# The transpose of a triangular inverse, made on VectorE instead of TensorE, in a chunked RWKV-7 scan

## The chip, the cores and the metric

One core of one Trainium2 chip runs the whole program: one encoder layer over two sequences of 1024 and 256 tokens. The metric is the device time of one launch in microseconds (us), the median of several runs. Before the change it is 2909.15 us (three runs, 2907.29 to 2909.81).

## The reference, cut to what matters

The layer is RMSNorm, an input projection, two mixers side by side (differential attention, and a bidirectional RWKV-7 scan), an output projection, an expert-choice layer of 16 experts and a final RMSNorm. The change touches the scan alone. For each of 8 heads of size 64 and for each direction the reference steps through the tokens:

```
def step(S, inp):
    r_t, w_t, k_t, v_t, a_t, b_t = inp
    Sa = jnp.einsum('bhij,bhj->bhi', S, a_t)
    S = S * w_t[:, :, None, :] + Sa[..., None] * b_t[:, :, None, :] + v_t[..., None] * k_t[:, :, None, :]
    y = jnp.einsum('bhij,bhj->bhi', S, r_t)
    return S, y
```

The kernel does this in chunks of 64 tokens. Inside a chunk the feedback through `Sa` becomes a linear system: for every chunk, head and direction a 64x64 matrix, one plus a strictly triangular A, has to be inverted, and the transpose of the inverse is what the later products use.

## The kernel before, in words

The scan is one block of the program, lines 835 to 1123. It makes 10 steps (`NG`), each of two chunks for both directions (`d` = 0 forward, 1 backward). Two heads share the 128 partitions, 64 each, so that a tile of one direction is 128x512: 8 items (`NI`) of 64 columns. Each engine has its own instruction stream, written out by hand, and streams meet only at semaphores; the order within a stream is the order of the program. PSUM banks 0 to 3 belong to direction 0, banks 4 to 7 to direction 1.

One step runs like this.

- **Pairs** (L889 to L898). TensorE multiplies `bt`, then `kt`, with `ar`; each product fills two banks of a direction. VectorE masks the first with `causal` into `bm`, the second into `km` (`mask_pairs`, L1050). From the `bm` pairs it also cuts the first level of A (L1060), adds the unit matrix (L1063) and so has `invT`, the transposed inverse of 2x2 blocks.
- **First transpose** (L899 to L903). TensorE turns `invT` by a product with the unit matrix, ScalarE copies the result to `inv` (L980).
- **Levels** 1 to 5 (`LEVELS` 2, 4, 8, 16, 32). Level l joins inverted blocks of m = `LEVELS[l]` to blocks of 2m. GpSimd has cut the level's part of A from `bm` into `alv` (L865, ten operations a step, direction 0 level 1, direction 1 level 1, direction 0 levels 2 to 5, direction 1 levels 2 to 5). TensorE multiplies `alv` with half of the columns of `inv` (the "ax" block, L904 to L911), ScalarE copies it to `prod` (L984), TensorE multiplies again (the "xax" block, L922 to L931): once for the update of `inv`, levels 1 to 4 only (L929), and once for that of `invT` (L930). VectorE adds the two to their halves (L1076, L1078) and releases the next level. Both directions take turns: ax 0, ax 1, xax 0, xax 1. At levels 2 to 4 TensorE also transposes one token tile of each direction between ax and xax (L912 to L921, "token turns"; ScalarE copies them at L988), and VectorE computes a part of the next step's `rates` after each direction's add (L1081).
- **State** (L932 to L959). With `invT` of the last level, TensorE computes outputs and the new state for the two chunks one after the other; VectorE meanwhile prepares the next step (`running`, `blocks`).

Every product here has fp32 operands and appears in the trace as two matmul records. A product of `heads` or `turned` is two, one for each 64 partitions.

Of the kernel before, what the change touches and what calls it, by code (L numbers as in the profile page):

```python
# [22 lines left out]
C = 64  # L23
# [30 lines left out]
def build(nc, tokens, gains, sub_g, w_in, lam_qk, par, w2, a2, g2, w_out, w_router,  # L54
# [3 lines left out]
    ALU = mybir.AluOpType  # L58
# [8 lines left out]
    with ExitStack() as ctx:  # L67
# [72 lines left out]
        def sem(name):  # L140
            sems[name] = ctx.enter_context(nc.semaphore(name))
            return sems[name]
# [645 lines left out]
        bd_ready = [sem(f"bd_ready{d}") for d in range(2)]  # L788
        pairs_psum = [sem(f"pairs_psum{d}") for d in range(2)]
        masks_ready = [sem(f"masks_ready{d}") for d in range(2)]  # L790
        first_psum = [sem(f"first_psum{d}") for d in range(2)]
        lvl_masked = [sem(f"lvl_masked{d}") for d in range(2)]
        tok_psum = [sem(f"tok_psum{d}") for d in range(2)]
        tok_read = [sem(f"tok_read{d}") for d in range(2)]
# [40 lines left out]
        with nc.Block() as block:  # L835
# [19 lines left out]
            @block.gpsimd  # L855
            def _(pool):
                pool.memset(prod_a.rearrange("p l a b -> p (l a b)"), 0.0)
                pool.memset(prod_b.rearrange("p l a b -> p (l a b)"), 0.0)
                pool.memset(yacc.rearrange("p a b -> p (a b)"), 0.0).then_inc(zeroed, 1)
                for g in range(NG):  # L860
                    for levels in ((1,), range(2, NL + 1)):
                        for d in range(2):
                            pool.wait_ge(masks_ready[d], 3 * g + 2)
                            for l in levels:
                                pool.tensor_tensor(alv[d][:, l - 1], bm[d][:, :, 0],  # L865
                                                   lvl[:, d, l:l + 1, :].broadcast_to([P, NI, C]),
                                                   ALU.mult).then_inc(lvl_masked[d], 1)

            @block.tensor
            def _(pe):  # L870
# [16 lines left out]
                def step(g):  # L887
                    par = g % 2
                    for b, x in ((0, bt), (2, kt)):  # L889
                        for d in range(2):  # L890
# [5 lines left out]
                                ins = heads(at_bank(d, b + i // 4, i % 4, 2 * C), x[d][:, i],  # L896
                                            ar[d][par][:, i].rearrange("p a b -> p (a b)"))
                            ins.then_inc(pairs_psum[d], 1)  # L898
                    for d in range(2):  # L899
                        pe.wait_ge(masks_ready[d], 3 * g + 2)  # L900
                        for i in range(NI):
                            ins = turned(at_bank(d, 0, i), invT[d][:, i])
                        ins.then_inc(first_psum[d], 1)  # L903
                    for l in range(1, NL + 1):  # L904
                        for d in range(2):
                            pe.wait_ge(inv_ready[d], NL * g + l)
                            pe.wait_ge(lvl_masked[d], NL * g + l)
                            for i in range(NI):
                                ins = heads(packed(at_bank(d, 0, i, C // 2), l), alv[d][:, l - 1, i],
                                            half_of(inv[d][:, i], l, d == 1))  # L910
                            ins.then_inc(ax_psum[d], 1)  # L911
                        for dt, q in TOKENS.get(l, ()):  # L912
                            if q == 0:
                                pe.wait_ge(masks_ready[dt], 3 * g + 3)
                                pe.wait_ge(vb_in[dt], 16 * g + 16)
                            else:
                                pe.wait_ge(tok_read[dt], NTOK * g + q)
                            x = (vb, bt, kt)[q][dt]
                            for i in range(NI):
                                ins = turned(at_bank(dt, 3, i), x[:, i])  # L920
                            ins.then_inc(tok_psum[dt], 1)  # L921
                        for d in range(2):  # L922
                            pe.wait_ge(prod_ready[d], NPR * g + l)
                            if l == 1:
                                pe.wait_ge(masks_ready[d], 3 * g + 3)
                            for i in range(NI):
                                x = prod(d, l)[:, i]
                                if l < NL:
                                    heads(packed(at_bank(d, 1, i, C // 2), l), invT[d][:, i], half_of(x, l, d == 1))  # L929
                                ins = heads(packed(at_bank(d, 2, i, C // 2), l), x, half_of(invT[d][:, i], l, d == 0))  # L930
                            ins.then_inc(xax_psum[d], 1)  # L931
                    for c in range(2):  # L932
                        for d in range(2):
# [30 lines left out]
            @block.scalar  # L964
            def _(act):
                def decays(g, d):
                    cum, exc = ext[d][:, 0], cin[d][:, 3]
                    act.wait_ge(cum_ready[d], g + 1)
                    for slot, src, sign in (((1, exc, 1), (2, cum, -1)) if d == 0 else ((1, exc, -1), (2, exc, 1))):
                        act.activation(ext[d][:, slot], src, ACT.Exp, scale=sign * DECAY)  # L970
                    act.activation(eb[:, g % 2, d, :].unsqueeze(2),
                                   cum.rearrange("p (a b) -> p a b", b=C)[:, :, C - 1:C],
                                   ACT.Exp, scale=DECAY)
                    act.drain()
                    act.activation(cum, cum, ACT.Exp, scale=(DECAY if d == 0 else -DECAY)).then_inc(exp_ready[d], 1)

                def step(g):
                    for d in range(2):
                        act.wait_ge(first_psum[d], g + 1)
                        act.copy(flat(inv[d]), bank(4 * d)).then_inc(inv_ready[d], 1)  # L980
                    for l in range(1, NL + 1):
                        for d in range(2):
                            act.wait_ge(ax_psum[d], NL * g + l)
                            act.copy(half_of(flat(prod(d, l)), l, d == 1),  # L984
                                     packed(bank(4 * d, W // 2), l)).then_inc(prod_ready[d], 1)
                        for dt, q in TOKENS.get(l, ()):
                            act.wait_ge(tok_psum[dt], NTOK * g + q + 1)
                            act.copy(flat((tokv, tokb, tokk)[q][dt]),  # L988
                                     bank(4 * dt + 3)).then_inc(tok_read[dt], 1)
                    for c in range(2):  # L990
                        for d in range(2):
                            act.wait_ge(g_psum[d], 2 * g + c + 1)
                            act.copy(flat(gu[d]), bank(4 * d + 3, RT * C)).then_inc(prod_ready[d], 1)
                        for d in range(2):
                            act.wait_ge(u_psum[d], 2 * g + c + 1)
                            act.copy(flat(gu[d]), bank(4 * d, RT * C)).then_inc(prod_ready[d], 1)
                        if c == 0 and g + 1 < NG:
                            for d in range(2):
                                decays(g + 1, d)

                for d in range(2):
                    decays(0, d)
                act.wait_ge(zeroed, 1)
                for g in range(NG):
                    step(g)

            @block.vector
            def _(v):
# [47 lines left out]
                def step(g):  # L1056
                    more = g + 1 < NG
                    for d in range(2):
                        v.wait_ge(pairs_psum[d], 2 * g + 1)
                        v.tensor_tensor(inv[d], pair_banks(d, 0).rearrange("p (a w b) -> p a w b", w=2, b=C)[:, :, 0],  # L1060
                                        lvl[:, d, 0:1, :].broadcast_to([P, NI, C]), ALU.mult)
                        v.drain()
                        v.tensor_tensor(invT[d], inv[d], ident2[:, :].unsqueeze(1).broadcast_to([P, NI, C]),  # L1063
                                        ALU.add)
                        v.drain().then_inc(masks_ready[d], 1)
                    for d in range(2):
                        mask_pairs(d, bm, 0)
                    for d in range(2):
                        v.wait_ge(pairs_psum[d], 2 * g + 2)
                        mask_pairs(d, km, 2)  # L1070
                    for l in range(1, NL + 1):
                        for d in range(2):
                            v.wait_ge(xax_psum[d], NL * g + l)
                            if l < NL:
                                x = half_of(flat(inv[d]), l, d == 1)
                                v.tensor_tensor(x, x, packed(bank(4 * d + 1, W // 2), l), ALU.add)  # L1076
                            x = half_of(flat(invT[d]), l, d == 0)
                            v.tensor_tensor(x, x, packed(bank(4 * d + 2, W // 2), l), ALU.add)  # L1078
                            v.drain().then_inc(inv_ready[d] if l < NL else invT_final[d], 1)
                            if more and 2 <= l <= 4:  # L1080
                                rates(g + 1, d, l - 2)  # L1081
                    for c in range(2):
# [849 lines left out]
```

## Time and profile before

| | |
|---|---|
| median of three runs | 2909.15 us |
| profiled execution, from its first to its last instruction (the span) | 2908.7 us |
| the scan's ten steps, from the first to the last (L1060 at 716.0, last L1096 at 1292) | about 576 us |
| busy share of the span: PE, DVE, ACT, POOL | 92%, 66%, 48%, 10% |
| granted clock of TensorE, mean over the span | 0.959 |

The profiled execution has no time beside its span; it lies 0.45 us under the median of the runs and within their range. PE is TensorE, DVE VectorE, ACT ScalarE, POOL GpSimd. A busy share over the whole span mixes stages with different limits: what the scan is worth has to be read inside the scan. Blocks of the program do not overlap, so that time taken from the scan's block moves everything behind it.

### The profile page before, as it was taken

What the parts mean: (1) busy time and instruction counts of PE and PEld (TensorE: products, weight loads), DVE (VectorE), ACT (ScalarE), POOL (GpSimd) and SP (SyncE); (2) the same over time, 40 slices, a digit from 0 to 9 for tenths busy, and PEclk for the clock granted to TensorE, in tenths of its full rate; (3) what the DMA queues carried; (4) which work ended last, traced back from release to release, by engine and by line L of the source; (5) the groups of instructions that cost most, each with busy time, mean ns of one, the idle gap of its engine ahead of it and who ended that gap; (6) DMA issues with size and microseconds to landing.
All of it is one profiled execution on the core that took longest, in us unless ns stands there. A gap on an engine that the chain in (4) does not pass through costs nothing. (4 is left out here: it accounts for less than half of the span.)

```text
span 2908.7 us, 90329 instructions
## 1 busy us (share of the span) xinstructions
PE 2672.2 (92%) x39296; PEld 2128.5 (73%) x39296; DVE 1926.5 (66%) x3170; ACT 1408.9 (48%) x2125; POOL 297.7 (10%) x251
## 2 busy tenths in 40 slices
PE   5999988996999999997946999999999999999994
PEld 3455544665999999984526888888888888888882
DVE  4244147886555555634258888898888888899872
ACT  3211145774222222222224676667667667667753
POOL 0000000002211221113200010000000110000100
PEclk8999998997999999997977999999999999999997
DMA  3113125003212221125317999999999999999974
GB/s 124 40 43 124 55 101 213 1 1 80 55 48 55 76 55 48 47 84 187 117 58 281 328 320 322 330 338 321 323 331 328 320 326 321 324 346 321 318 263 161
DMA packets 283495, 547.81 MB, mean 188 GB/s; under 512 B 13376, under 2 KB 97088, under 8 KB 283168
## 3 DMA queue, kind: packets, MB, share of 16 engines
q1 hardware_dynamic: 274320, 508.63, 50.1%
q0 software_dynamic: 8848, 34.08, 4.5%
q8 instruction: 295, 4.83, 0.7%
q14 instruction: 32, 0.26, 0.0%
HBM read 490.24 MB, written 52.43 MB: 187 GB/s over the span
## 5 line engine op out<-in xcount | busy, mean ns | idle before, releaser
L1738 DVE SCALAR_TENSOR_TENSOR arena<-arena 128x1024 f16<-128x1024 f32 x768 | 898.2, 1219 | 49.6 <-ACT arena L1683 42.2
L1635 PE MATMUL ps<-arena 128*128 128x160 f16 x12288 | 857.4, 233 | 7.3 <-DVE arena L1773 4.2
L1635 PEld LDWEIGHTS ps<-arena 128*128 128x128 f16 x12288 | 853.8, 98 | 11.0 <-DVE arena L1773 4.6
L1683 ACT ACTIVATE arena<-arena 128x1024 f16<-128x1024 f32 x768 | 760.1, 1049 | 90.8 <-PE ps L1663 90.4
L879 PE MATMUL ps<-arena 64*64 64x32 f32 (+2 forms) x14080 | 500.9, 224 | 22.7 <-DVEq L1044 21.4
L879 PEld LDWEIGHTS ps<-arena 64*64 64x64 f32 x14080 | 481.7, 135 | 28.7 <-DVEq L1044 21.6
L1653 PE MATMUL ps<-arena 128*128 128x512 f16 x1536 | 342.6, 379 | 0.0
L387 PE MATMUL ps<-arena 128*128 128x512 f16 (+1 forms) x1584 | 285.7, 344 | 0.7 <-ACT arena L236 0.7
L1653 PEld LDWEIGHTS ps<-arena 128*128 128x128 f16 x1536 | 145.1, 98 | 176.9 <-DVE arena L1738 6.3
L387 PEld LDWEIGHTS ps<-arena 128*128 128x128 f16 x1584 | 154.9, 98 | 131.8 <-ACT arena L236 1.2
L1704 ACT ACTIVATE arena<-ps 128x160 f32<-128x160 f32 x256 | 77.8, 304 | 258.0 <-PE ps L1635 257.8
L865 POOL TENSOR_TENSOR arena<-arena,lvl 128x512 f32<-128x512 f32 x100 | 123.8, 1277 | 429.0 <-DVEq L1054 428.2
L1076 DVE TENSOR_TENSOR arena<-arena,ps 128x256 f32<-128x256 f32 x80 | 33.7, 421 | 183.2 <-PE ps L879 183.2
L1766 DVE SCALAR_TENSOR_TENSOR arena<-ps,arena 128x160 f32<-128x160 f32 x256 | 82.0, 320 | 102.6 <-ACT arena L1704 101.0
L305 DVE SCALAR_TENSOR_TENSOR arena<-arena 128x1024 f16<-128x1024 f32 x22 | 26.9, 1225 | 181.2 <-ACT arena L241 181.2
L984 ACT COPY arena<-ps 128x256 f32<-128x256 f32 x100 | 37.7, 377 | 203.2 <-PE ps L879 203.2
L241 ACT ACTIVATE arena<-arena 128x1024 f16<-128x1024 f32 x22 | 23.1, 1055 | 217.5 <-PE ps L387 217.5
L1385 PE MATMUL ps<-arena 128*128 128x512 f16 x480 | 108.9, 385 | 13.6 <-POOL arena L1375 13.6
L1585 POOL TENSOR_TENSOR carry<-carry 1x1 f32<-1x1 f32 x16 | 2.9, 183 | 1086.3 <-ACT arena L1721 1086.3
L652 ACT ACTIVATE arena<-arena 128x1024 f32<-128x1024 f32 (+1 forms) x80 | 81.6, 1020 | 44.5 <-DVE arena L702 44.4
L602 PE MATMUL ps<-arena 64*128 64x512 f32 (+1 forms) x288 | 89.3, 635 | 13.3 <-PEq L434 8.6
L1385 PEld LDWEIGHTS ps<-arena 128*128 128x128 f16 x480 | 47.5, 100 | 68.4 <-issue 17.3
(227 smaller groups left out, 2770.2 us busy)
## 6 DMA issues: line engine op xcount, KB each, us to landing
arena<-w_gate SPq DMA_DIRECT2D x128, 1024.0 KB, 6.3
arena<-w_up SPq DMA_DIRECT2D x128, 1024.0 KB, 6.4
arena<-w_down SPq DMA_DIRECT2D x128, 1024.0 KB, 6.9
arena<-feat SPq DMA_DIRECT2D x120, 256.0 KB, 4.6
feat<-arena SPq DMA_DIRECT2D x20, 640.0 KB, 3.0
arena<-w_in SPq DMA_DIRECT2D x21, 512.0 KB, 3.9
arena<-tokens SPq DMA_DIRECT2D x20, 512.0 KB, 4.0
feat<-arena POOLq DMA_DIRECT2D x1, 7680.0 KB, 22.8
```

The source lines that it names most:

```text
L387: ins = pe.matmul(ps[:, b * 2048 + o:b * 2048 + o + c], wb2[:, b, w, k * P:(k + 1) * P], hT2[:, x, k, o:o + c], start=(k == 0 and n == 0), ...
L602: ins = pe.matmul(ps[:, m * T0 + o:m * T0 + o + w], qk[rows, h, t0 + i * P:t0 + (i + 1) * P], qk[rows, HEADS_A + h, t0 + o:t0 + o + w], st ...
L652: act.activation(sc[:, u % 2, m, 0:n], sc[:, u % 2, m, 0:n], ACT.Exp, bias=srow[:, u % NR, m:m + 1], accum_out=srow[:, u % NR, 2 + m:3 + m ...
L865: pool.tensor_tensor(alv[d][:, l - 1], bm[d][:, :, 0], lvl[:, d, l:l + 1, :].broadcast_to([P, NI, C]), ALU.mult).then_inc(lvl_masked[d], 1)
L879: ins = pe.matmul(out[h], lhsT[h], rhs[h], start=start, stop=stop)
L1385: ins = pe.matmul(bank(2 * b + half), ot2[:, b, x, k], wo2[:, k, w, half * 512:(half + 1) * 512], start=(k == 0 and n == 0), stop=(k == KD ...
L1635: ins = pe.matmul(ps[:, o:o + SLOTS], part(4 * c + 2 * w + k // 4, pw) [:, k % 4, f * P:(f + 1) * P], xT2[:, px, k], start=(k == 0 and i = ...
L1653: pe.matmul(bank(2 + half), hid2[:, px, n, 0:CAP0], part(k, pw)[:, f, half * 512:(half + 1) * 512], start=first, stop=last)
L1683: act.activation(split[k % SPLIT][:, q * PW:(q + 1) * PW], ring[k % RING][:, q * PW:(q + 1) * PW], ACT.Copy, scale=W_SCALE).then_inc(w_hi, 1)
L1704: act.activation(sil[:, n % 2], ps[:, (n % 2) * 512:(n % 2) * 512 + SLOTS], ACT.Silu, scale=1.0 / W_SCALE).then_inc(silu_ready, 1)
L1738: v.scalar_tensor_tensor(split[k % SPLIT][:, WCH + q * PW:WCH + (q + 1) * PW], ring[k % RING][:, q * PW:(q + 1) * PW], W_SCALE, split[k % ...
L1766: v.scalar_tensor_tensor(h32[:, n % 2], ps[:, (n % 2) * 512 + SLOTS:(n % 2) * 512 + 2 * SLOTS], 1.0 / W_SCALE, sil[:, n % 2], ALU.mult, AL ...
```

## The change

The diff drops the first transpose on TensorE and its copy on ScalarE, and the product for `inv` at levels 1 to 4 with its add. In their place VectorE makes `inv` from `invT` with `v.transpose`, which transposes each 32x32 block of its 128x512 operand in place of that block: once after the first level and once after each of levels 1 to 4. It also moves the masking of `bm` ahead of the first level, direction by direction, and renumbers `masks_ready` (2 a step instead of 3). The product for `invT` now writes bank 1 instead of bank 2.

```
# TensorE
-                    for d in range(2):
-                        pe.wait_ge(masks_ready[d], 3 * g + 2)
-                        for i in range(NI):
-                            ins = turned(at_bank(d, 0, i), invT[d][:, i])
-                        ins.then_inc(first_psum[d], 1)
...
                             pe.wait_ge(prod_ready[d], NPR * g + l)
-                            if l == 1:
-                                pe.wait_ge(masks_ready[d], 3 * g + 3)
                             for i in range(NI):
                                 x = prod(d, l)[:, i]
-                                if l < NL:
-                                    heads(packed(at_bank(d, 1, i, C // 2), l), invT[d][:, i], half_of(x, l, d == 1))
-                                ins = heads(packed(at_bank(d, 2, i, C // 2), l), x, half_of(invT[d][:, i], l, d == 0))
+                                ins = heads(packed(at_bank(d, 1, i, C // 2), l), x, half_of(invT[d][:, i], l, d == 0))
# ScalarE
-                    for d in range(2):
-                        act.wait_ge(first_psum[d], g + 1)
-                        act.copy(flat(inv[d]), bank(4 * d)).then_inc(inv_ready[d], 1)
# VectorE
                     for d in range(2):
                         v.wait_ge(pairs_psum[d], 2 * g + 1)
+                        mask_pairs(d, bm, 0)
                         v.tensor_tensor(inv[d], pair_banks(d, 0).rearrange("p (a w b) -> p a w b", w=2, b=C)[:, :, 0],
                                         lvl[:, d, 0:1, :].broadcast_to([P, NI, C]), ALU.mult)
                         v.drain()
                         v.tensor_tensor(invT[d], inv[d], ident2[:, :].unsqueeze(1).broadcast_to([P, NI, C]),
                                         ALU.add)
-                        v.drain().then_inc(masks_ready[d], 1)
-                    for d in range(2):
-                        mask_pairs(d, bm, 0)
+                        v.drain()
+                        v.transpose(flat(inv[d]), flat(invT[d])).then_inc(inv_ready[d], 1)
...
                             v.wait_ge(xax_psum[d], NL * g + l)
+                            x = half_of(flat(invT[d]), l, d == 0)
+                            v.tensor_tensor(x, x, packed(bank(4 * d + 1, W // 2), l), ALU.add)
                             if l < NL:
-                                x = half_of(flat(inv[d]), l, d == 1)
-                                v.tensor_tensor(x, x, packed(bank(4 * d + 1, W // 2), l), ALU.add)
-                            x = half_of(flat(invT[d]), l, d == 0)
-                            v.tensor_tensor(x, x, packed(bank(4 * d + 2, W // 2), l), ALU.add)
-                            v.drain().then_inc(inv_ready[d] if l < NL else invT_final[d], 1)
+                                v.drain()
+                                v.transpose(flat(inv[d]), flat(invT[d])).then_inc(inv_ready[d], 1)
+                            else:
+                                v.drain().then_inc(invT_final[d], 1)
```

GpSimd's wait becomes `masks_ready[d] >= 2 * g + 1`, that of the token turns `2 * g + 2`.

## Rows read from the trace of the kernel before

**Rows 1.** Busy time by stretch, one step: PE, PEld, DVE, ACT, POOL, then granted clock.
```profile
831.80:889.40 57.60, 57.05 (x1802) 56.43 (x1800) 32.55 (x61) 15.00 (x34) 12.38 (x10) 1.00 0.22 59
```
**Rows 2.** Waits in the ten steps: who, for whom, us in total, times, longest.
```profile
DVE arena L1076 <- PE ps L879: 183.2, 80, 5.0
```
**Rows 3.** Timeline of VectorE, one step: start, duration (us), line, operation, [idle before].
```profile
831.83 0.69 DVE L1060 TENSOR_TENSOR arena<-ps,lvl 128x512 f32<-128x512 f32 x1 [0.41 <-PE ps L879]
832.60 0.69 DVE L1063 TENSOR_TENSOR arena<-arena,ident 128x512 f32<-128x512 f32 x1
...
835.16 5.26 DVE L1051 TENSOR_TENSOR arena<-ps,causal 128x1024 f32<-128x1024 f32 x4
...
850.32 0.42 DVE L1076 TENSOR_TENSOR arena<-arena,ps 128x256 f32<-128x256 f32 x1 [4.99 <-PE ps L879]
...
851.18 0.69 DVE L1024 TENSOR_TENSOR arena<-arena 128x512 f32<-128x512 f32 x1
852.18 0.42 DVE L1076 TENSOR_TENSOR arena<-arena,ps 128x256 f32<-128x256 f32 x1 [0.30 <-PE ps L879]
...
857.92 0.42 DVE L1076 TENSOR_TENSOR arena<-arena,ps 128x256 f32<-128x256 f32 x1 [4.17 <-PE ps L879]
...
860.12 0.41 DVE L1078 TENSOR_TENSOR arena<-arena,ps 128x256 f32<-128x256 f32 x1
...
865.52 0.42 DVE L1076 TENSOR_TENSOR arena<-arena,ps 128x256 f32<-128x256 f32 x1 [4.17 <-PE ps L879]
...
870.33 0.42 DVE L1078 TENSOR_TENSOR arena<-arena,ps 128x256 f32<-128x256 f32 x1 [1.37 <-PE ps L879]
871.26 0.42 DVE L1078 TENSOR_TENSOR arena<-arena,ps 128x256 f32<-128x256 f32 x1 [0.51 <-PE ps L879]
...
880.44 0.69 DVE L1038 SCALAR_TENSOR_TENSOR arena<-arena 128x512 f32<-128x512 f32 x1
881.04 0.68 DVE L1039 TENSOR_TENSOR arena<-arena 128x512 f32<-128x512 f32 x1
...
889.17 0.69 DVE L1060 TENSOR_TENSOR arena<-ps,lvl 128x512 f32<-128x512 f32 x1 [0.41 <-PE ps L879]
```
**Rows 4.** Timeline of ScalarE, the same step.
```profile
838.00 0.59 ACT L980 COPY arena<-ps 128x512 f32<-128x512 f32 x1 [12.21 <-PE ps L884]
...
846.58 0.37 ACT L984 COPY arena<-ps 128x256 f32<-128x256 f32 x1 [0.70 <-PE ps L879]
...
848.48 0.59 ACT L988 COPY arena<-ps 128x512 f32<-128x512 f32 x1 [0.35 <-PE ps L884]
...
861.79 0.37 ACT L984 COPY arena<-ps 128x256 f32<-128x256 f32 x1 [0.70 <-PE ps L879]
```
**Rows 5.** Timeline of GpSimd, the same step.
```profile
836.49 12.45 POOL L865 TENSOR_TENSOR arena<-arena,lvl 128x512 f32<-128x512 f32 x10 [45.15 <-DVEq L1054]
```
**Rows 6.** Groups by line and form: xcount, busy us, mean ns of one, idle before.
```profile
L1015 DVE TENSOR_TENSOR_SCAN arena<-restart,arena 128x512 f32<-128x512 f32 x20 | 24.4, 1221 | 10.3 <-DMA arena<-feat 9.2
L1051 DVE TENSOR_TENSOR arena<-ps,causal 128x1024 f32<-128x1024 f32 x40 | 49.0, 1225 | 4.8
L1063 DVE TENSOR_TENSOR arena<-arena,ident 128x512 f32<-128x512 f32 x20 | 13.8, 692 | 1.6
L334 DVE TENSOR_SCALAR arena<-arena,small 128x1024 f32 x14 | 10.5, 753 | 3.8 <-issue 3.8
L334 DVE TENSOR_SCALAR arena<-arena,small 128x256 f32 x14 | 4.9, 347 | 0.0
```
**Rows 7.** Busy time by stretch, after the scan: columns as in rows 1.
```profile
1300.00:1320.00 20.00, 16.91 (x145) 12.96 (x144) 12.06 (x11) 8.26 (x10) 4.59 (x2) 0.91 1.02 411
```

More of the change, by code:

```diff
@@ L790, in build @@
         masks_ready = [sem(f"masks_ready{d}") for d in range(2)]
-        first_psum = [sem(f"first_psum{d}") for d in range(2)]
         lvl_masked = [sem(f"lvl_masked{d}") for d in range(2)]
@@ L862, in _ @@
                         for d in range(2):
-                            pool.wait_ge(masks_ready[d], 3 * g + 2)
+                            pool.wait_ge(masks_ready[d], 2 * g + 1)
                             for l in levels:
@@ L913, in step @@
                             if q == 0:
-                                pe.wait_ge(masks_ready[dt], 3 * g + 3)
+                                pe.wait_ge(masks_ready[dt], 2 * g + 2)
                                 pe.wait_ge(vb_in[dt], 16 * g + 16)
```

## The prediction

> **What bounds the kernel now.** I read the busy time by stretch first: in one step of the scan (57.6 us) PE is busy 57.05 us at a granted clock of 1.00, DVE 32.55, ACT 15.00, POOL 12.38 [rows 1]. PE looks like the bound. The waits agree: at L1076 VectorE waits for PE 183.2 us in 80 waits [rows 2]. But a busy PE can still be held back by a chain, so I read one step's timeline and measured distances between the instructions that wait for PE, which need no modelled end of a matmul:
> - One block of 16 fp32 products for one direction (32 records) takes 0.93 us: at level 5 the two xax blocks release their adds at 870.33 and 871.26 [rows 3]. That is 0.029 us a record. The doubled xax block of levels 1 to 4 takes 1.86 (850.32 to 852.18).
> - The token turns take 846.58 to 848.48, 1.90 for both directions [rows 4].
> - From the end of an add (860.12 + 0.41 = 860.53) [rows 3] to the ScalarE copy behind the ax block that it released (861.79) [rows 4] is 1.26. Without 0.93 of block, 0.33 remains for the two hand-overs. So direction 1 is late by a little already: VectorE's chain stands just behind PE.
> - A clean level (2 to 3, 3 to 4) takes 850.32 to 857.92 to 865.52, 7.60 each; level 4 to 5 takes 865.52 to 870.33, 4.81 [rows 3].
>
> **What is removed.** Per step 32 products of the first transpose and 4 x 32 of the update of `inv`: 160 products, 320 records x 0.029 = 9.3 us of PE, 93 us over ten steps. If nothing else were late, that would be the gain. ACT's two copies of 0.59 (838.00, [rows 4]) and DVE's add of 0.42 at L1076 go too; ACT is idle 12.2 us before that copy, so they count only in the chain.
>
> **What is added.** Ten transposes a step, 128x512 fp32, SBUF to SBUF, on VectorE. The trace has none, so their price T is bounded by operations of VectorE on fp32. Below: one source, SBUF, costs 753 ns for 1024 columns and 347 for 256 [rows 6], by the slope 347 + 256 x 0.53 = 0.48 us for 512. Above: the running scan, 1.22 us for the same 512 columns [rows 6]. Between them stands the plain add of two operands in SBUF, the same shape and type, at 0.69 [rows 6]: one column per step of the engine. I take T = 0.69: it lies nearer that than two columns or half a column per step.
>
> The Trainium skill ("VectorE: DVE Perf Modes", The three transpose paths) gives 311 ns for a 128x128 bf16 transpose on VectorE; an estimate from it, with the slope of a column per 0.96 GHz cycle that the page's tables use, is 0.71 us, and the sum would be 2878.1 by it. No transpose of VectorE is in this trace to compare.
>
> **Levels 2 to 4, worked out.** Time 0 is the start of direction 0's add. Its 0.42 and a drain (832.60 - 831.83 - 0.69 = 0.08 [rows 3]) put the transpose at 0.50, its end at 1.19. An operation without a drain behind it lets the next start 0.08 before its end (881.04 - 880.44 = 0.60 for 0.69 [rows 3]): `rates` (0.69) starts at 1.11. Direction 1's add stands behind both on VectorE's stream: 1.72, though PE has its block ready at 0.93. Its transpose runs 2.22 to 2.91. The ax block behind it releases ScalarE 1.26 later, at 4.17; token turns 1.90, 6.07; xax of direction 0 0.93: **7.00** where 7.60 was. Gain 0.60, twice. The cover is gone here: the second product's 0.93 hid VectorE's work for the other direction, and what is late next is VectorE's line of add, transpose, rates, add, transpose.
>
> Level 4 to 5 has no token turns: 4.17 + 0.93 = 5.10 where 4.81 was: a loss of 0.29, since level 5 never had the second product.
>
> **The start of a step.** Time 0 is the start of VectorE's first operation (831.83). Now it is the mask of `bm`, direction 0: 1.225 [rows 6]; four in 5.26 [rows 3] make a distance of 1.345 with its drain and signal. Then L1060 at 1.35, L1063 at 2.12, transpose 2.89 to 3.58. Direction 1: mask 3.49, L1060 4.84, L1063 5.61, transpose 6.38 to 7.07. PE has finished the `km` pairs earlier (before, the copy behind the first transpose came at 6.17 [rows 4]), so direction 0 is not late; direction 1's ax releases ScalarE at 7.07 + 1.26 = 8.33 and xax 0 is done at 9.26. VectorE meanwhile masks `km`: 6.99 and 8.33, so the add of level 1 starts at 9.68; transpose 10.18 to 10.87; direction 1's add 10.79, transpose 11.29 to 11.98; ScalarE could be released at 13.24. GpSimd is later still: its first operation starts 836.49 - 835.16 = 1.33 after a mask's start [rows 3, 5]. Direction 1's first can start at 3.49 + 1.33 = 4.82 and its level 2 is the sixth from there at 1.245 each (12.45 / 10 [rows 5]): 12.29, so that ScalarE is released at 12.29 + 1.26 = 13.55. Before that was at 846.58 - 831.83 = 14.75. Then 1.90 + 0.93 bring direction 0's add of level 2 to 16.38, before 850.32 - 831.83 = 18.49: gain 2.11.
>
> **Sum.** 2.11 + 2 x 0.60 - 0.29 = 3.02 us a step. The state part behind it keeps its order, its products and its waits and moves as it stands; the loads of the next step (issued behind the blocks of the step before) have landed long before and nothing new is queued on SP. Ten steps: 30.2. The last step has no rates, so direction 1's add comes 0.61 earlier at three levels: 1.8. In all 32.0 us. Against the profiled execution's own 2908.7 (0.45 under the runs' median): **2876.7 us**.
>
> What T is worth: each 0.1 us of it costs 0.2 at each of three levels (two transposes in line), and at the start 0.1 as long as GpSimd is the later one (0.31 of room), 0.4 beyond. At 0.48 the time is 2862.0, at 0.95 it is 2899.6, and at T = 1.04 nothing is left.
>
> Two more bounds. GpSimd's masks ran beside VectorE operations with an operand in PSUM; now four operations with all operands in SBUF (three transposes and L1063 of direction 1) lie in the stretch before direction 1's level 2. I take no cost; if GpSimd stood still during them, 4 x 0.69 = 2.8 a step. And the granted clock: PE now pauses twice a level.
>
> In the trace, a stretch with PE busy 16.91 of 20 us had a granted clock of 0.91 between its two levels of 1.2 and 2.4 GHz [rows 7], where the gapless scan has 1.00 [rows 1]. The Trainium skill ("TensorE: Matmul & The Clock Gate", A second HAM failure mode) has a rule against this change: short idle times between groups of matmuls can set the clock swinging between its levels, and the throughput suffers.
>
> **The rivals.**
> - **Two steps of the engine per column (slower).** Place: VectorE's line in every level. If T is the scan's 1.22, 0.53 more: 3 x 1.06 at the levels and 4 x 0.53 - 0.31 = 1.81 at the start, 4.99 a step against 3.02: 10 x 1.97 - 1.8 = 17.9 slower, **2926.6**. It decides from T = 1.04. For it: fp32 through an array that regroups lanes may need two passes. Against: every plain fp32 operation here goes at a column per step or faster. 11%.
> - **PE is the only bound.** All 93 us come: **2816**. For it: PE's 57.05 of 57.6. Against: the 0.33 of hand-over already shows in direction 1's ax blocks. 5%.
> - **GpSimd held.** 2.8 of the 3.02 go: 2908.7 - 2.2 - 1.8 = **2904.7**. 6%.
> - **The clock swings.** With 0.91 granted, 18% of the scan at half clock; of some 540 us that adds 9%, 49 us, against 32 gained: **2926**. For it [rows 7]; against: there single pauses are longer than a microsecond, here about half a microsecond to 0.8. 4%. By the page's rule this would be the outcome; the trace so far shows no swing in the scan.
> - That it doesn't do what it says: up to level 4 the inverse is made of blocks of at most 32, so a 32x32 block transpose is the whole transpose. No chance given.
>
> **How the numbers follow.** My sum, with T between 0.48 and 0.95: 74%. The measurement of this kernel can't tell less than 0.2% (5.8 us) from no change. Faster: 74 + 5 = 79%; within: the GpSimd case, 6%; slower: 11 + 4 = 15%. The range reaches from T = 0.48 with a little more (2858) to T = 0.95 (2900); the case of the full 93 us, the two slower cases and the held GpSimd stay outside.
>
> **What would show it.** VectorE's group for the transpose has ten per step and a mean near 0.69; a mean above 1.04 makes me wrong. The add of direction 1 starts 1.72 behind that of direction 0 at levels 2 to 4, and PE waits for VectorE at both ax blocks. A level takes 7.0, level 4 to 5 5.1. At level 2 PE waits for GpSimd in direction 1. A step takes some 54.3 us and the granted clock stays at 1.00. Levels near 5.7 us would mean that PE alone is the bound.

## The result and the profile after

The changed kernel takes 2926.26 us (median of 4 runs, 2923.36 to 2928.77), the kernel before in the same comparison 2908.22. The ratio is 1.0062, 95% interval 1.0047 to 1.0076: slower by about 18 us, where 32 us less were forecast. The profiled execution has a span of 2927.0 us and a mean granted clock of 0.935 (before 0.959).

The transposes cost what they were expected to. Groups of VectorE by line (count, busy us, mean ns, idle before); L1051 is now the add of the unit matrix, L1054 and L1065 are the transposes:

```profile
L1065 DVE STREAM_TRANSPOSE arena<-arena 128x512 f32<-128x512 f32 x80 | 56.9, 711 | 6.2
L1051 DVE TENSOR_TENSOR arena<-arena,ident 128x512 f32<-128x512 f32 x20 | 20.4, 1021 | 1.9 <-issue 0.4
L1054 DVE STREAM_TRANSPOSE arena<-arena 128x512 f32<-128x512 f32 x20 | 14.2, 711 | 1.6
```

The chain through the levels is there too. VectorE's timeline of one step (start, duration, line), from the mask of `bm` at 839.97:

```profile
839.97 1.23 DVE L1038 TENSOR_TENSOR arena<-ps,causal 128x1024 f32<-128x1024 f32 x1 [0.41 <-PE ps L878]
...
842.09 1.03 DVE L1051 TENSOR_TENSOR arena<-arena,ident 128x512 f32<-128x512 f32 x1
...
846.25 0.69 DVE L1051 TENSOR_TENSOR arena<-arena,ident 128x512 f32<-128x512 f32 x1 [0.42 <-issue]
...
860.13 0.42 DVE L1062 TENSOR_TENSOR arena<-arena,ps 128x256 f32<-128x256 f32 x1 [6.48 <-PE ps L878]
...
861.84 0.41 DVE L1062 TENSOR_TENSOR arena<-arena,ps 128x256 f32<-128x256 f32 x1
...
867.05 0.42 DVE L1062 TENSOR_TENSOR arena<-arena,ps 128x256 f32<-128x256 f32 x1 [3.45 <-PE ps L878]
...
873.98 0.42 DVE L1062 TENSOR_TENSOR arena<-arena,ps 128x256 f32<-128x256 f32 x1 [3.45 <-PE ps L878]
...
879.03 0.42 DVE L1062 TENSOR_TENSOR arena<-arena,ps 128x256 f32<-128x256 f32 x1 [1.58 <-PE ps L878]
...
899.42 1.22 DVE L1038 TENSOR_TENSOR arena<-ps,causal 128x1024 f32<-128x1024 f32 x1 [0.40 <-PE ps L878]
```

A level takes 6.92 (860.13 to 867.05) and 6.93, where [rows 3] had 7.60; level 4 to 5 takes 5.05, before 4.81. But the add of level 2 comes at 860.13 - 839.97 = 20.16 us of the step, before at 18.49, and from level 5's add to the next step's first operation (899.42) it is 20.39, before 889.17 - 870.33 = 18.84. The step shown takes 59.45. The other steps of this trace, each from first mask to first mask, take 57.98 to 65.35 (mean 60.41, before 57.77). From VectorE's first operation of the scan to its first one behind it, the scan takes 603.3 us instead of 579.3. That is 24.1 us more; the program behind the scan is 5.9 us shorter (1607.5 against 1613.4), so that only some 18 us are left of it.

The same step by stretch shows why (columns as in [rows 1], the seventh number behind the stretch is the granted clock, 1.00 for 2.4 GHz and 0.50 for 1.2):

```profile
840.00:846.00 6.00, 6.00 (x128) 5.95 (x123) 5.43 (x6) 0.00 (x0) 2.14 (x2) 1.00 0.87 222
846.00:848.00 2.00, 0.28 (x12) 0.21 (x8) 1.67 (x3) 0.39 (x1) 2.00 (x2) 1.00 0.02 7
848.00:859.00 11.00, 11.00 (x224) 11.00 (x222) 4.33 (x6) 1.73 (x4) 8.68 (x8) 0.53 0.01 4
859.00:879.50 20.50, 17.66 (x572) 17.00 (x570) 10.38 (x19) 5.17 (x11) 0.00 (x0) 1.00 0.10 28
879.50:882.50 3.00, 3.00 (x62) 3.00 (x60) 2.03 (x3) 0.37 (x1) 0.00 (x0) 0.50 0.00 0
882.50:899.40 16.90, 16.35 (x508) 15.94 (x506) 12.03 (x27) 6.16 (x15) 0.00 (x0) 0.99 0.32 86
```

PE's timeline of the step names the pauses ([idle before <- who ended it]): the one at the start, for direction 1's first transpose, and the two of a level.

```profile
847.79 8.02 PE L878 MATMUL ps<-arena 64*64 64x32 f32 x160 [1.72 <-DVE arena L1054]
...
861.40 1.12 PE L878 MATMUL ps<-arena 64*64 64x32 f32 x32 [0.38 <-DVE arena L1065]
863.09 1.12 PE L878 MATMUL ps<-arena 64*64 64x32 f32 x32 [0.57 <-DVE arena L1065]
```

Right behind the first pause the granted clock is at its lower level for some ten microseconds of this step: 224 matmul records in 11.00 us, 0.049 each where 0.029 was usual. It falls a second time at 879.5, behind levels in which PE pauses twice each, and the state products run at the lower clock for 3 us. A share of PE that reads as fully busy (11.00 of 11.00) hides this; the clock column shows it. All ten steps of this trace have at least two such falls, of some 4 to 12 us; the two longest steps (64.16 and 65.35 us) have four. Before, every stretch of the scan had 1.00.

### The profile page after: what moved, and what is told of

Its sections match the earlier page's. It is cut to its first block and busy times, and to the rows that moved or that the text cites. A ratio compares the mean times of both kernels' runs of the same rounds, so it can differ in the third digit from the quotient of the medians.

```text
span 2927.0 us, 83909 instructions
## 1 busy us (share of the span) xinstructions
PE 2645.4 (90%) x36096; PEld 2097.0 (72%) x36096; DVE 1965.9 (67%) x3190; ACT 1397.1 (48%) x2105; POOL 301.6 (10%) x251
## 5 line engine op out<-in xcount | busy, mean ns | idle before, releaser
L1623 PEld LDWEIGHTS ps<-arena 128*128 128x128 f16 x12288 | 850.8, 98 | 8.9 <-DVE arena L1735 3.2
L878 PE MATMUL ps<-arena 64*64 64x32 f32 (+2 forms) x11520 | 475.7, 236 | 70.7 <-DVE arena L1065 30.5
L878 PEld LDWEIGHTS ps<-arena 64*64 64x64 f32 x11520 | 449.1, 147 | 81.9 <-DVE arena L1065 38.6
L1641 PEld LDWEIGHTS ps<-arena 128*128 128x128 f16 x1536 | 145.0, 98 | 177.0 <-DVE arena L1726 6.3
L387 PEld LDWEIGHTS ps<-arena 128*128 128x128 f16 x1584 | 154.9, 98 | 131.7 <-ACT arena L236 1.2
L1062 DVE TENSOR_TENSOR arena<-arena,ps 128x256 f32<-128x256 f32 x100 | 41.5, 415 | 179.2 <-PE ps L878 178.4
L1651 PEld LDWEIGHTS ps<-arena 128*32 128x32 f16 x3072 | 76.2, 97 | 28.5 <-issue 27.1
```

The lines of the kernel that those rows point to most:

```text
L387: ins = pe.matmul(ps[:, b * 2048 + o:b * 2048 + o + c], wb2[:, b, w, k * P:(k + 1) * P], hT2[:, x, k, o:o + c], start=(k == 0 and n == 0), ...
L878: ins = pe.matmul(out[h], lhsT[h], rhs[h], start=start, stop=stop)
L1623: ins = pe.matmul(ps[:, o:o + SLOTS], part(4 * c + 2 * w + k // 4, pw) [:, k % 4, f * P:(f + 1) * P], xT2[:, px, k], start=(k == 0 and i = ...
L1641: pe.matmul(bank(2 + half), hid2[:, px, n, 0:CAP0], part(k, pw)[:, f, half * 512:(half + 1) * 512], start=first, stop=last)
```

## The experiments

Theory A: the pauses that the removed products leave on TensorE bring the granted clock down, and that is the whole loss. Theory B: the new chain through VectorE and GpSimd is too long by itself. All runs of a comparison share the runs of the kernel before. "Extra products" below are products whose results land in PSUM columns that nobody reads; they only keep TensorE going:

```
def filler(bank_, n):        # 2n products, 4n records
    for i in range(n):
        turned(ps[:, bank_ * 512 + 256 + 64 * (i % 4):bank_ * 512 + 320 + 64 * (i % 4)], bt[0][:, i % NI])
```

**Pauses filled at the start only.** Ahead of direction 1's ax block of level 1:

```
+    if l == 1 and d == 1:
+        filler(1, 15)
```

> The changed kernel, with 30 extra products on TensorE (60 records, about 1.7 us) between the level-1 ax blocks of the two directions, where it paused 1.7 us; their results land in columns that nobody reads. Theory A (the pauses make the granted clock fall to its lower level, and that is the loss): the clock stays at 1.00 through levels 1 and 2, direction 0's add of level 2 comes at about 17 us of the step instead of 20.2, and a step takes 55 to 57 us depending on whether the second fall (at level 5) stays; the whole 2880 to 2897 us. Theory B (the chain through VectorE and GpSimd at the start is too long, whatever the clock): no gain, or extra work: 2926 or more.

Measured 2914.64 us, ratio 1.0014 (1.0001 to 1.0027): neither forecast. The first fall is later and shorter, but there still is one, and the second stays. One step by stretch:

```profile
840.30:849.00 8.70, 8.70 (x218) 8.61 (x214) 7.79 (x9) 0.41 (x1) 4.80 (x4) 1.00 0.57 156
849.00:854.00 5.00, 3.75 (x124) 3.56 (x121) 3.57 (x6) 0.77 (x2) 5.00 (x5) 1.00 0.01 3
854.00:857.50 3.50, 3.50 (x73) 3.50 (x72) 0.00 (x0) 0.96 (x2) 3.03 (x3) 0.51 0.02 5
...
877.50:882.00 4.50, 4.50 (x108) 4.50 (x106) 2.80 (x5) 0.37 (x1) 0.00 (x0) 0.62 0.02 4
```

PE's timeline shows what stood before the first of these falls: two pauses at level 2, the second of them for GpSimd's mask.

```profile
851.92 1.12 PE L878 MATMUL ps<-arena 64*64 64x32 f32 x32 [0.80 <-DVE arena L1071]
853.50 1.48 PE L878 MATMUL ps<-arena 64*64 64x32 f32 x32 [0.45 <-POOL arena L864]
```

So in this run the clock fell behind pauses far shorter than the one at the start, two of them in one level.

**All pauses filled.** The same, and in every later level:

```
+    elif l > 1:
+        filler(*((4, 4) if d == 0 else (1, 6)))
```

> As the run with filled starts, and in levels 2 to 5 also 8 extra products before direction 0's ax block and 12 before direction 1's, where TensorE paused about 0.4 and 0.6 us. Theory A: granted clock 1.00 throughout the scan, a level 6.9 to 7.0 us, the state part back at 18.8 us, a step about 54.7 us, the whole 2878 to 2884 us. Theory B: 2926 us or more.

Measured 2876.67 us, ratio 0.9878 (0.9861 to 0.9894). The granted clock is 1.00 over the step:

```profile
882.00:936.95 54.95, 54.09 (x1696) 53.39 (x1694) 36.14 (x62) 13.81 (x32) 12.81 (x10) 1.00 0.22 58
```

VectorE's timeline of that step: the chain is the same as in the changed kernel, only the adds are earlier.

```profile
882.01 1.22 DVE L1046 TENSOR_TENSOR arena<-ps,causal 128x1024 f32<-128x1024 f32 x1 [0.41 <-PE ps L878]
...
884.13 1.03 DVE L1059 TENSOR_TENSOR arena<-arena,ident 128x512 f32<-128x512 f32 x1
...
887.94 1.04 DVE L1059 TENSOR_TENSOR arena<-arena,ident 128x512 f32<-128x512 f32 x1
...
899.22 0.42 DVE L1070 TENSOR_TENSOR arena<-arena,ps 128x256 f32<-128x256 f32 x1 [4.56 <-PE ps L878]
...
906.14 0.42 DVE L1070 TENSOR_TENSOR arena<-arena,ps 128x256 f32<-128x256 f32 x1 [3.45 <-PE ps L878]
```

GpSimd's masks for direction 1 (the sixth of these nine is the one for its level 2) and TensorE's ax block of level 2 for direction 1, in the same step:

```profile
887.17 11.55 POOL L864 TENSOR_TENSOR arena<-arena,lvl 128x512 f32<-128x512 f32 x9 [2.56 <-DVEq L1049]
...
895.30 1.07 PE L878 MATMUL ps<-arena 64*64 64x32 f32 x32
```

Level 2's add comes at 17.21 instead of 20.16, a level still takes 6.92, and the step is 54.95 instead of 59.45. The clock is 1.00 in all ten steps. This run adds work on the engine that looked like the bound, and nothing else, and is 50 us faster than the changed kernel; its scan is 49.1 us shorter (554.2 against 603.3), so that nearly all of it is gained there. Theory B falls: its chain is still in this run, and with it the kernel is faster than before the change.

**Pauses filled in the levels only.** The line for `l == 1` left out.

> The changed kernel with the extra products in levels 2 to 5 only (8 and 12 a level), none at the start. Theory A (pauses of TensorE bring the granted clock down): the pause of 1.7 us at the start stays, the clock falls behind it for 5 to 10 us of every step, the levels and the state part run at 1.00; a step about 58 us, the whole 2900 to 2920 us, against 2876.7 with all pauses filled. If the start's pause alone is harmless: 2877 to 2880 us.

Measured 2901.36 us, ratio 0.9973 (0.9962 to 0.9983), in the range of theory A. The pause at the start alone brings the clock down, once in each of the first nine steps of this trace, for 8 to 15 us; the rest of the step runs at full clock:

```profile
838.00:841.00 3.00, 1.27 (x44) 1.16 (x41) 2.50 (x4) 0.39 (x1) 3.00 (x3) 1.00 0.02 5
841.00:852.00 11.00, 11.00 (x234) 11.00 (x231) 3.58 (x6) 1.73 (x4) 8.02 (x7) 0.56 0.01 3
852.00:891.00 39.00, 38.45 (x1252) 37.97 (x1252) 24.44 (x48) 11.71 (x27) 0.00 (x0) 0.99 0.17 46
```

The tenth step has the same pause, and no fall behind it:

```profile
1255.60 2.99 PE L878 MATMUL ps<-arena 64*64 64x32 f32 x96 [1.72 <-DVE arena L1060]
```

```profile
1255.00:1301.00 46.00, 44.30 (x1472) 43.55 (x1472) 15.77 (x34) 9.88 (x23) 9.46 (x8) 1.00 0.01 4
```

So such a pause does not bring the clock down every time.

Both places of the loss are needed to explain the whole: filling the start takes about 12 us off the changed kernel (2914.64), filling the levels 25, both 50.

**The levels changed alone.** First transpose, its copy and the masks as before the change; VectorE's transpose at levels 1 to 4 only.

```
+    for d in range(2):                                  # TensorE, ahead of the levels, as before
+        pe.wait_ge(masks_ready[d], 3 * g + 2)
+        for i in range(NI):
+            ins = turned(at_bank(d, 0, i), invT[d][:, i])
+        ins.then_inc(first_psum[d], 1)
...
-    v.transpose(flat(inv[d]), flat(invT[d])).then_inc(inv_ready[d], 1)      # after the first level only
```

> Only the levels are changed: first transpose on TensorE, its copy on ScalarE and the order of the masks as before; levels 1 to 4 with VectorE's transpose. Theory A: no pause of 1.7 us at the start; the saving is 2.1 us a step at a clock of 1.00, 2887 us; if pauses of about 1 us behind level 1 (TensorE waits for GpSimd's mask of direction 1) are enough to bring the clock down, it loses some of that, up to 2910. Theory B (the start's chain is the loss): 2887 us, with the clock not mattering.

Measured 2930.98 us, ratio 1.0065 (1.0048 to 1.0081), slower than either theory said. I had taken the pause at the start for the main cause; without it the clock falls as well. PE's timeline has this pause at level 2, for GpSimd's mask of direction 1, and the clock is down behind it and again from 857.5 and from 874:

```profile
848.92 1.12 PE L879 MATMUL ps<-arena 64*64 64x32 f32 x32 [1.24 <-POOL arena L865]
```

```profile
849.00:855.00 6.00, 6.00 (x156) 6.00 (x157) 0.50 (x2) 1.54 (x3) 3.45 (x3) 0.72 0.29 82
...
857.50:861.00 3.50, 3.50 (x70) 3.50 (x72) 0.40 (x1) 0.37 (x1) 0.00 (x0) 0.51 0.00 0
...
874.00:882.00 8.00, 8.00 (x176) 8.00 (x174) 4.58 (x6) 1.70 (x5) 0.00 (x0) 0.57 0.01 2
```

Here too not every such pause is followed by a fall. The step before, which begins at 777.18 and takes 58.16 us instead of 61.25, has the same pause, and its clock stays at 1.00 behind it; it falls only at 813, for 7 us, behind the pauses of levels 3 to 5:

```profile
790.76 1.12 PE L879 MATMUL ps<-arena 64*64 64x32 f32 x32 [1.24 <-POOL arena L865]
```

```profile
791.00:813.00 22.00, 19.17 (x626) 18.51 (x623) 9.96 (x18) 6.06 (x13) 3.31 (x3) 1.00 0.10 28
```

**The start changed alone.** VectorE's transpose after the first level; levels with both products on TensorE and both adds.

```
+    if l < NL:                                          # TensorE and VectorE: levels as before
+        heads(packed(at_bank(d, 1, i, C // 2), l), invT[d][:, i], half_of(x, l, d == 1))
...
-    v.transpose(flat(inv[d]), flat(invT[d])).then_inc(inv_ready[d], 1)      # in the levels only
```

> Only the start is changed: VectorE's transpose after the first level, masks of bm first; the levels with both update products on TensorE and both adds as before. Theory A: the pause at the start stays, the clock falls behind it for some 10 us a step, and a step takes 3 to 5 us longer than before: 2940 to 2960 us. Theory B: the start's own length is the loss; direction 0's add of level 1 comes at about 11 us as before, so 2909 to 2915 us.

Measured 2972.48 us, ratio 1.0202 (1.0185 to 1.0219): theory A, a little over its range. The steps are longer than theory A said, by 7 us (64.85 against 57.77 before) instead of 3 to 5. One pause a step (1.73 us), and the clock at its lower level behind it, until 869:

```profile
851.00:853.50 2.50, 1.46 (x28) 1.46 (x30) 2.30 (x4) 0.00 (x0) 2.50 (x2) 0.69 0.01 3
853.50:866.00 12.50, 12.50 (x240) 12.50 (x239) 2.45 (x5) 1.14 (x3) 7.42 (x7) 0.50 0.01 3
```

The start's change by itself is the slowest of these versions: it leaves TensorE as much work as before in the levels, and part of that is done at the lower clock.

**Useful work in the pauses.** The token turns, which stood together behind the ax blocks, go where TensorE paused; extra products stay at the start and at level 5.

```
 for d in range(2):
+    for dt, q in TOKENS.get(l, ())[d:d + 1]:
+        ...                                             # the turn of direction d, as before
+    if l == 1 and d == 1:
+        filler(1, 15)
+    elif l == NL:
+        filler(*((4, 4) if d == 0 else (1, 6)))
     pe.wait_ge(inv_ready[d], NL * g + l)
```

> Useful work in the pauses of levels 2 to 4 instead of extra products: the token turn of direction 0 goes ahead of ax 0, that of direction 1 between ax 0 and ax 1, ScalarE's copies in the same order; extra products stay at the start (30) and at level 5 (8 and 12). If TensorE's pauses were what a level still loses, a level takes its TensorE work, 4 x 0.93 + 1.90 = 5.6 us instead of 6.9: 1.3 saved at three levels (at level 2 GpSimd's mask of direction 1 may hold it), 3 to 4.5 us a step, the clock at 1.00: 2832 to 2847 us. If VectorE's line of add, transpose, rates, add, transpose sets the level whatever TensorE does: 6.9 us stay, 2877 us.

Measured 2835.51 us, ratio 0.9743 (0.9724 to 0.9761): 2.6% faster than before. A step and its adds of direction 0 at levels 2, 3 and 4:

```profile
867.87:918.54 50.67, 50.12 (x1576) 49.60 (x1574) 36.15 (x63) 13.85 (x32) 12.81 (x10) 1.00 0.23 64
```

```profile
883.44 0.42 DVE L1070 TENSOR_TENSOR arena<-arena,ps 128x256 f32<-128x256 f32 x1 [2.92 <-PE ps L878]
...
889.04 0.42 DVE L1070 TENSOR_TENSOR arena<-arena,ps 128x256 f32<-128x256 f32 x1 [2.12 <-PE ps L878]
...
894.64 0.42 DVE L1070 TENSOR_TENSOR arena<-arena,ps 128x256 f32<-128x256 f32 x1 [2.13 <-PE ps L878]
```

A level takes 5.60, TensorE's own work at full clock (4 x 0.93 + 1.90 = 5.62). In the 6.92 before, the token turns stood behind VectorE's line; TensorE waited in that line with the turns still undone.

**The same without extra products.** Only the order of the token turns.

> The same order of the token turns, without any extra products. Theory A: the pause at the start (1.7 us) and the short ones at level 5 stay, so the clock falls once or twice a step: 2 to 5 us a step more than with them, 2860 to 2890 us. If the clock only falls where pauses come close together: near the run with extra products, 2835 to 2850 us.

Measured 2896.96 us, ratio 0.9961 (0.9947 to 0.9976), 7 us over theory A's range. The extra products, which compute nothing, are worth 61 us here (2896.96 - 2835.51). In the step that begins at 827.91 the clock is down twice, from 836 to 844 behind the pause at the start (1.72) and from 860 to 871 around level 5:

```profile
863.00:868.00 5.00, 5.00 (x98) 5.00 (x98) 1.23 (x3) 0.37 (x1) 0.00 (x0) 0.50 0.01 3
```

**GpSimd's first mask later.** In the version with spread turns and extra products:

```
+    if d == 0:
+        pool.wait_ge(inv_ready[d], NL * g + 1)
```

> As the run with spread token turns and extra products, and GpSimd's first mask of direction 0 waits until VectorE's first transpose is done, so that it does not run beside the add of the unit matrix (0.69 alone, 1.03 beside GpSimd). If that overlap costs VectorE 0.34 on the way to direction 1's first transpose, the add is back at 0.69 for direction 0 and a step is 0.3 us shorter: 3 us less than that run. If the add's length has another cause: no change.

Measured 2835.54 us against 2835.51: no change. The add of direction 0 is back at its length (one step's rows, then direction 1's beside GpSimd):

```profile
871.61 0.69 DVE L1061 TENSOR_TENSOR arena<-arena,ident 128x512 f32<-128x512 f32 x1
...
875.09 1.13 DVE L1061 TENSOR_TENSOR arena<-arena,ident 128x512 f32<-128x512 f32 x1
```

So GpSimd beside it is what lengthens the add, but a step went from 50.67 to 50.57 only. The step shown begins at 869.50. Direction 1's first transpose ends 7.51 us into it, 0.25 earlier than in the run before (7.76), but TensorE takes up the block that waits for it at 7.79, hardly earlier than there (7.82):

```profile
877.29 2.97 PE L880 MATMUL ps<-arena 64*64 64x32 f32 x96
```

TensorE does not pause ahead of it: the thirty extra products still run when the transpose is done. Whether fewer of them would bring the 0.3 us is not shown.

## Why the prediction was wrong

- **The price of the transpose** was right: 0.711 us against 0.69. The estimate from the Trainium skill ("VectorE: DVE Perf Modes", The three transpose paths) was 0.71, and the trace agrees. The rival of two steps per column is out: its 2926.6 us is what was measured, but by chance, for another reason.
- **The levels** were right: 6.92 against 7.00, 5.05 against 5.10, direction 1's add 1.71 behind direction 0's against 1.72 (861.84 - 860.13).
- **The start of the step** was 0.83 short even at full clock: 17.21 in the run with all pauses filled, against 16.38. That run's rows show where. Direction 0's add of the unit matrix takes 1.03 beside GpSimd's first mask and 0.69 alone [rows 6], so that GpSimd's masks for direction 1 begin at 887.17 - 882.01 = 5.16 instead of 4.82: 0.34. A mask takes 11.55 / 9 = 1.283 instead of 1.245, which over the six that count is 0.23. The mask of level 2 is then done at about 894.87 (887.17 + 6 x 1.283), but TensorE takes up the block only at 895.30, since extra products stand before it; that is most of the rest. Direction 1's add, 1.04 here, did not end last. I had bounded this overlap as a loss of GpSimd's; of what counts here, 0.34 fell on VectorE and 0.23 on GpSimd. The Trainium skill ("SBUF — State Buffer", Who interferes with whom) says that a VectorE instruction with two inputs in SBUF contends with a GpSimd instruction that reads SBUF, and that the order of issue decides which of them waits. The run with the later mask agrees with the first half, 0.69 for direction 0; no run here tries the order.
- **The state part "moves as it stands"** failed: 20.39 instead of 18.84, since the clock fell around its first products; with all pauses filled it was 18.85 (936.97 - 918.12).
- **The granted clock** is the step that failed: the sum took it to stay at 1.00 and put nothing for it. In the changed kernel it fell in every step, and with the pauses filled the same chain is 50 us faster (2876.67 against 2926.26). I had priced the fall at 49 us, and 2926 us, but gave it 4%, on the ground that the pauses here were shorter than those of [rows 7] and that the scan before had 1.00. The scan before had hardly a pause, so that its 1.00 was no evidence for a scan with them. Nor had I written down the longest one, which my own schedule holds: direction 0's first ax block could release ScalarE at 6.17 - 0.95 + 0.93 = 6.15 and direction 1's at 8.33, which leaves 8.33 - 0.93 - 6.15 = 1.25 us of idle PE at the start of each step; 1.72 was measured. That 49 us was so near is luck: it carries the 0.91 of a stretch behind the scan over to the scan, where the pauses lie otherwise.
- **The forecast's figure**, 2876.7, comes back with filled pauses (2876.67), but part of that agreement is chance. The scan itself gained 25.1 us (554.2 against 579.3) where 32.0 were forecast, and the program behind it was 6.5 us shorter (1606.9 against 1613.4). The sum had put nothing for that. It is no accident of one execution: behind the scan, the traces of all eight kernels with the new start take 1606.3 to 1608.4 us, and those of the kernel before and of the run with the old start 1613.4 and 1612.9. Why, no run explains.

In every step of the changed kernel the clock fell behind pauses and rose again when TensorE had run on without one. The Trainium skill's rule that I cited against the change ("TensorE: Matmul & The Clock Gate", A second HAM failure mode: short idle times between groups set the clock swinging) agrees with these traces.

What stays open: how short or how rare the pauses would have to be for the clock to stay. Pauses of 0.38 and 0.57 at three levels in a row (3 to 5) ended in a fall in the changed kernel; with the start filled, two pauses at one level (0.80 and 0.45) did; in the run without extra products the clock fell at 860, where TensorE had paused only 0.61 and 0.37 since it had last risen at 844; with the levels changed alone, pauses of 0.39 and 1.24 at one level were followed by a fall in one step and not in the step before it; and with the levels filled, the start's pause of 1.72 brought a fall in nine steps and none in the tenth. Filling the pauses shows that without them the clock does not fall; what decides whether a given pause is followed by a fall is not shown.

## What to carry to other kernels

Work that is taken off a busy TensorE leaves pauses where another engine's chain now ends last, and the pauses can have a price of their own: behind them the granted clock can be at half for several microseconds, in which a matmul record took about 0.05 us here instead of 0.029. Before moving work off TensorE, write down each pause that the new schedule leaves and plan what fills it: work that has to be done anyway and depends on nothing in the chain, as the token turns here, or even products that nobody reads. Read the clock column over short stretches, since a half-clock TensorE shows as fully busy.

## What the runs showed of the hardware

- Behind a pause of 1.7 us on TensorE the granted clock stood at its lower level for 11 us of gapless work in the steps shown of the changed kernel and of the run with filled levels (8 to 15 us over the first nine steps of the latter; in its tenth there was no fall); behind 0.80 and 0.45 in one level, for 3.5 us. Behind 0.39 and 1.24 in one level it fell in one step and stayed at 1.00 in another.
- VectorE's 32x32 block transpose of 128x512 fp32, SBUF to SBUF, takes 0.711 us. GpSimd's masks have a mean of 1.277 us before, 1.279 with the transposes in the levels alone, and 1.315 with the new start alone, where the add of two SBUF operands runs beside them too. That add takes 0.69 us alone and 1.03 beside a mask.
- Thirty products that nobody reads, with twenty at each later level, made the changed kernel 50 us faster.
